# Memory features through GpSimd's queue, jobs picked by free banks, and another order of the four programs in the text

**Trace summary.** How to read it: one execution, slowest core, us unless ns; L and a number is a source line. 1 busy time by engine, 2 the same in 40 slices (tenths; PEclk the granted TensorE clock), 3 DMA queues, 4 the chain that set the end, 5 groups by cost and what they waited for, 6 DMA issues and landing times.

```text
span 723.5 us, 10399 instructions; the slowest of 8 cores (697.7 to 723.5 us)
## 1 busy us (share of the span) xinstructions
PE 659.4 (91%) x3562; PEld 317.2 (44%) x3562; DVE 392.2 (54%) x650; ACT 347.1 (48%) x543; POOL 41.2 (6%) x78
## 2 busy tenths in 40 slices
PE   2699999999997989999999998898889999999990
PEld 0244455443333655544445444444434444444440
DVE  1459732556656543454566477868786434334341
ACT  2246421035555524788745787887884322222220
POOL 6101011100000110000000000000000000000000
PEclk9999999999999999999999999999999999999995
DMA  8999603424245378366200010101799444443412
GB/s 185 226 257 303 112 19 73 76 36 81 38 88 138 49 130 143 66 120 136 42 19 12 2 40 5 38 0 41 166 226 228 156 158 159 149 158 138 155 59 69
DMA packets 18748, 77.68 MB, mean 107 GB/s; under 512 B 3112, under 2 KB 4328, under 8 KB 15088
## 3 DMA queue, kind: packets, MB, share of 16 engines
q0 software_dynamic: 8672, 43.82, 30.0%
q1 hardware_dynamic: 10000, 32.96, 13.6%
HBM read 94.08 MB, written 11.53 MB: 146 GB/s over the span
## 4 chain that ended last, share of the span: by engine, by line
PE 73%; DMA 9%; DVE 6%; ACT 4%; issue 3%; SPq 1%; POOL 1%; POOLq 0%; DVEq 0%; ACTq 0%
PE psd L1332 73%; DMA wq_r<-wti 3%; DMA xms_r<-xm 3%; DMA w_r<-wmk 2%; DMA qv_r<-qu_r 1%; DVE gA_r L1823 1%; ACT pmb_r L1773 1%; DVE acc_r L1823 1%; SPq L2287 1%; ACT rim_r L1782 1%; ACT V_r L1756 1%; DVE xm_r L1969 1%; DVE psd L2023 0%; DVE rim_r L1823 0%; ACT rim_r L1634 0%
## 5 line engine op out<-in xcount | busy, mean ns | idle before, releaser
L1332 PE MATMUL psd<-x_r,w_r 128*128 128x512 bf16 (+1 forms) x1152 | 237.1, 361 | 0.0
L1332 PEld LDWEIGHTS psd<-x_r,w_r 128*128 128x128 bf16 x1152 | 111.4, 98 | 114.3 <-issue 4.5
L1332 PE MATMUL psd<-wo_r,gA_r 128*128 128x512 bf16 x352 | 83.1, 379 | 0.1
L1792 ACT ACTIVATE junk_r<-xo_r 128x512 f32<-128x512 f32 x44 | 27.7, 629 | 113.9 <-DVE xo_r L1823 113.9
L1773 ACT ACTIVATE pmb_r<-psd 128x768 bf16<-128x768 f32 (+2 forms) x80 | 66.6, 872 | 7.6 <-PE psd L1332 6.5
L1823 DVE TENSOR_TENSOR xo_r<-psd,xo_r 128x512 f32<-128x512 f32 x44 | 30.3, 689 | 68.2 <-PE psd L1332 68.2
L1332 PE MATMUL psd<-x_r,wkv_r 128*128 128x512 bf16 (+1 forms) x192 | 41.6, 375 | 19.2 <-DMA wkv_r<-wkv 19.2
L1706 ACT ACTIVATE ze_r<-z_r 128x512 f32<-128x512 f32 (+1 forms) x48 | 28.4, 591 | 59.8 <-DVE z_r L1823 59.3
L1332 PEld LDWEIGHTS psd<-wo_r,gA_r 128*128 128x128 bf16 x352 | 34.3, 98 | 41.5 <-issue 0.6
L1332 PE MATMUL psd<-wo_r,gS_r 128*128 128x512 bf16 x176 | 45.2, 379 | 0.0
L1332 PE MATMUL psd<-wo_r,gM_r 128*128 128x512 bf16 x176 | 45.2, 379 | 0.0
(11 more groups left out here) (147 smaller groups left out, 812.5 us busy)
## 6 DMA issues: line engine op xcount, KB each, us to landing
w_r<-wti POOLq DMA_DIRECT2D x24, 512.0 KB, 6.6
xo_r<-xo SPq DMA_DIRECT2D x11, 1024.0 KB, 5.5
out<-xo_r SPq DMA_DIRECT2D x20, 512.0 KB, 3.2
xs_r<-xu POOLq DMA_DIRECT2D x8, 1024.0 KB, 29.9
wo_r<-wo POOLq DMA_DIRECT2D x4, 2048.0 KB, 19.8
w_r<-wmk POOLq DMA_DIRECT2D x8, 512.0 KB, 6.6
xs_r<-xu POOLq DMA_DIRECT2D x4, 768.0 KB, 49.5
wkv_r<-wkv POOLq DMA_DIRECT2D x4, 512.0 KB, 19.3
```

Of the source, the lines that this page charges most:

```text
L1332: return e.matmul(out, lhsT=l, rhs=r, start=s0, stop=s1, skip_group_check=True)
L1792: e.activation(out=M.t[R.ring("junk", n)][:, :], in_=x[:, c * 512:c * 512 + 512], func=AF.Square, accum_out=sv[:, c:c + 1]).then_inc(S["ac ...
```

**Timings so far.**

| what | value |
|---|---|
| median time | 723.62 us |
| profiled execution, its own time | 725.07 us |
| span of the trace (core 4) | 723.5 us |
| spans of cores 0 to 7 | 721.7, 701.6, 697.7, 706.6, 723.5, 702.2, 703.4, 704.6 us |
| core 3: its last four stores issued | from 701.12 us, for 1.89 us |
| TensorE (PE) busy, core 4 | 659.4 us (91%) |
| VectorE (DVE), ScalarE (ACT), GpSimd (POOL) busy | 54%, 48%, 6% |
| DMA in the chain of waits for the memory features | 2.6% of the span |

**Reference program.**

```python
h = rms_norm(x, g_in)
(c_q, c_kv, k_pe, z_mla, q_swa, k_swa, v_swa, z_swa, q_mem, z_mem) = split_cols(h @ w_in, IN_SIZES)
y_mla = mla_attention(c_q, c_kv, k_pe, g_q, g_kv, w_uq, w_ukv, cos, sin) * silu(z_mla)   # block-causal
y_swa = swa_attention(q_swa, k_swa, v_swa, sinks, rel_table) * silu(z_swa)               # window of 2 chunks
y_mem = memory_attention(q_mem, rms_norm(mem, g_mem), w_mem_kv) * silu(z_mem)            # 256 memory tokens
y = concatenate([y_mla, y_swa, y_mem]) @ w_out
out = rms_norm(x + y, norm_final)
```

**Patch.** Five things. (1) The four quarters of the memory features are issued on GpSimd's queue at one time, into four buffers with a semaphore each; before, SyncE issued each into the one buffer when the quarter before it had been used up. (2) The choice among the next jobs takes into account when enough PSUM banks are free. (3) `TUNE` has other values (how many jobs are looked at, where the memory features are called for, when results are copied by ScalarE) and a new one, `fill`: gate columns woven in with the banded attention. (4) The nest of branches is turned: before, program 0 stood first in the text, then 1, 2, 3; now 1, 2, 3, 0. (5) The last tile's four stores share a semaphore, and SyncE waits for it behind the whole nest, not inside each program. The search for places in SBUF may also try further seeds when the first does not fit.

```diff
-BEGIN, PARTED, LATE, MB_US, SWAP = 9.0, (8.0, 12.0, 12.0, 12.0), .2, 2.95, 6.0
-TUNE = ((10, 6, 1.2, 3, 7, 6, 1.0), (8, 0, 1.2, 3, 8, 6, 1.0), (10, 0, 2.6, 4, 5, 6, 1.0), (8, 2, 2.6, 4, 7, 6, 0.6))
+BEGIN, PARTED, LATE, MB_US, SWAP = 9.0, (12.0, 8.0, 12.0, 12.0), .2, 2.95, 6.0
+TUNE = ((14, 0, 1.2, 3, 8, 6, 1.0, 1), (8, 0, 1.2, 3, 8, 6, 1.0, 0), (10, 4, 2.6, 4, 5, 6, 0.3, 0), (8, 10, 2.6, 4, 7, 6, 0.6, 0))
...
-        self.ahead, self.mem, self.spread, self.nh, self.gates, self.late, self.copy = TUNE[role]
+        self.ahead, self.mem, self.spread, self.nh, self.gates, self.late, self.copy, self.fill = TUNE[role]
...
+    def banks_free(self, n):
+
+        c = [b for b in range(0, 8, n) if not any(self.held[b:b + n])]
+        return min([max(x[0] for x in self.empty[b:b + n]) for b in c], default=1e9)
...
-                t = max(self.now, j[2]() if j[2] else 0.0) + .4 * i
+                t = max(self.now, j[2]() if j[2] else 0.0, self.banks_free(j[4]) if len(j) > 4 else 0.0) + .4 * i
...
-        t = self.now
+        at = self.now
         for q in range(4):
-            s, d = self.buf("xms", [128, 4, 256], F32), "qtm" if q == 0 else self.buf("sqm", [128, 4, 256], BF16)
-            t = self.load("sp", t, ("xm", q), "xm", [s], 1, .5)
+            s = self.buf("xms_%d" % q, [128, 4, 256], F32)
+            self.load("pool", self.now, ("xm", q), "xm%d" % q, [s], 1, .5)
+        for q in range(4):
+            s, d, t = "xms_%d" % q, "qtm" if q == 0 else self.buf("sqm", [128, 4, 256], BF16), max(self.end["xm", q], at + 5.0 * q)
             for i in range(4):
-                self.put("dve", t, ("gm", q, i), on_vector_bf16(256), [s, "xm", "gv"])
+                self.put("dve", t + 1.2 * i, ("gm", q, i), on_vector_bf16(256), [s, "xm", "gv"])
...
-        M = self.weave(swa, z("qm", 0, 4))
+        f = self.fill
+        M = self.weave(swa, z("qm", 0, 4) + z("zA", 0, f))
         M.insert(len(M) - self.mem, J(0.0, "own", self.mem_in))
         M += z("zS", 0, 2)
-        M += self.weave(z("zS", 2, 4) + z("zA", 0, 1), mkv) + self.weave(z("zA", 1, self.gates), att)
+        M += self.weave(z("zS", 2, 4) + z("zA", f, f + 1), mkv) + self.weave(z("zA", f + 1, self.gates), att)
...
-                e = self.load("sp", e, ("st", i, j), "st%d_%d" % (i % SLOTS["xo"], j), [x] + (["xl_%d" % j] if last else []), 1, 1.0 / m)
+                e = self.load("sp", e, ("st", i, j), "stl" if last else "st%d_%d" % (i % SLOTS["xo"], j), [x] + (["xl_%d" % j] if last else []), 1, 1.0 / m)
...
-        if op[0] == "st":
+        if op[0] == "st" and R.landed[op][0] != "stl":
             w.wait_ge(R.landed[op][0], R.count[R.landed[op][0]])
...
-        with e.If_ne(role, 3):
-            with e.If_ne(role, 2):
-                with e.If_ne(role, 1):
-                    program(0)
+        with e.If_ne(role, 0):
+            with e.If_ne(role, 3):
+                with e.If_ne(role, 2):
+                    program(1)
                 with e.Else():
-                    program(1)
+                    program(2)
             with e.Else():
-                program(2)
+                program(3)
         with e.Else():
-            program(3)
+            program(0)
...
         by_role(e, "sp", program)
+
+        e.wait_ge(sems["stl"], 64)
```

More of the change, by code:

```diff
@@ L529, in mem_in @@
         self.buf("qtm", [128, 4, 256], BF16)
-        t = self.now
+        at = self.now
         for q in range(4):
-            s, d = self.buf("xms", [128, 4, 256], F32), "qtm" if q == 0 else self.buf("sqm", [128, 4, 256], BF16)
-            t = self.load("sp", t, ("xm", q), "xm", [s], 1, .5)
+            s = self.buf("xms_%d" % q, [128, 4, 256], F32)
+            self.load("pool", self.now, ("xm", q), "xm%d" % q, [s], 1, .5)
+        for q in range(4):
+            s, d, t = "xms_%d" % q, "qtm" if q == 0 else self.buf("sqm", [128, 4, 256], BF16), max(self.end["xm", q], at + 5.0 * q)
             for i in range(4):
-                self.put("dve", t, ("gm", q, i), on_vector_bf16(256), [s, "xm", "gv"])
+                self.put("dve", t + 1.2 * i, ("gm", q, i), on_vector_bf16(256), [s, "xm", "gv"])
             t1 = self.put("act", max(t, self.end.get(("foldm", q - 1), 0.0)), ("sqm", q), on_scalar(1024), [s, d])
-            t = max(self.end["gm", q, 3], t1)
             if q:
@@ L700, in P @@
             return (16 * columns(self.TQ[u]), lambda: self.proj(k, c, u),
-                    lambda: max(self.w_there(k, c), self.gate_there(k, c, u)), "own")
+                    lambda: max(self.w_there(k, c), self.gate_there(k, c, u)), "own", 1)
         def J(cost, s, f, *a):
@@ L732, in phase1 @@
         self.run(self.weave(qs, *side[:1]) if side else qs)
-        swa = [(1.5, lambda qb=qb, i=i: self.swa_a(qb, i), lambda qb=qb: self.end.get(("swaB", qb - 2), 1e9 if qb > 1 else 0.0), "swa")
+        swa = [(1.5, lambda qb=qb, i=i: self.swa_a(qb, i), lambda qb=qb: self.end.get(("swaB", qb - 2), 1e9 if qb > 1 else 0.0), "swa", 2)
                for qb in range(self.n) for i in range(len(self.band(qb)[4]))]
-        mkv = [(1.8, lambda k=k, c=c: self.mem_kv(k, c), lambda: self.end.get(("r", "m"), 1e9) - 1.5, "own")
+        mkv = [(1.8, lambda k=k, c=c: self.mem_kv(k, c), lambda: self.end.get(("r", "m"), 1e9) - 1.5, "own", 1)
                for k in ("mk", "mv") for c in range(4)]
-        att = [(1.0, lambda i=i: self.mem_a(i), lambda i=i: self.end.get(("memB", i - 2), 1e9 if i > 1 else 0.0), "mem")
+        att = [(1.0, lambda i=i: self.mem_a(i), lambda i=i: self.end.get(("memB", i - 2), 1e9 if i > 1 else 0.0), "mem", 2)
                for i in range(len(self.mems))]
-        M = self.weave(swa, z("qm", 0, 4))
+        f = self.fill
+        M = self.weave(swa, z("qm", 0, 4) + z("zA", 0, f))
         M.insert(len(M) - self.mem, J(0.0, "own", self.mem_in))
         M += z("zS", 0, 2)
-        M += self.weave(z("zS", 2, 4) + z("zA", 0, 1), mkv) + self.weave(z("zA", 1, self.gates), att)
+        M += self.weave(z("zS", 2, 4) + z("zA", f, f + 1), mkv) + self.weave(z("zA", f + 1, self.gates), att)
         later = [x for l in side[1:] for x in l]
@@ L770, in end @@
                 self.load_rest(u + 1, h, self.now)
-        l = [(c, begin, there, "rest"), (c, lambda: self.kvr(u, 1), None, "rest")]
+        l = [(c, begin, there, "rest", 2), (c, lambda: self.kvr(u, 1), None, "rest")]
         if u == self.no:
@@ L1237, in place @@
         near = {n: [m for m in names if not (span[m][1] + APART <= span[n][0] or span[n][1] + APART <= span[m][0])] for n in mine}
[L1238 to L1261, removed]
@@ new lines, in place @@
+        best = None
+        for seed in (3, 1, 2, 4, 5, 6, 7, 8):
+            if best is not None and best[3] <= SBUF1 - SBUF0:
+                break
+            rnd, good, mark = np.random.RandomState(seed), None, None
+            for trial in range(500):
+                if trial < 10:
+                    c = (1, 5, 20, 60, 200)[trial % 5] * 2.0
+                    g = {n: nbytes[n] ** (1 + trial // 5) * (span[n][1] - span[n][0] + c) for n in mine}
+                else:
+                    g = {n: good[n] * (rnd.uniform(.4, 2.5) if rnd.uniform() < .1 else 1.0) for n in mine}
+                at = dict(here)
+                for n in sorted(mine, key=lambda n: -g[n]):
+                    a = 0
+                    for lo, hi in sorted((at[m], at[m] + nbytes[m]) for m in near[n] if m in at):
+                        if lo - a >= nbytes[n]:
+                            break
+                        a = max(a, hi)
+                    at[n] = a
+                top = max(at[n] + nbytes[n] for n in at)
+                before = {n: [m for m in names if at[m] < at[n] + nbytes[n] and at[n] < at[m] + nbytes[m] and span[m][1] <= span[n][0]]
+                          for n in mine} if best is None or top <= SBUF1 - SBUF0 else {}
+                tight = sum(max(0.0, 8.0 - span[n][0] + max(span[m][1] for m in before[n])) for n in before if before[n])
+                key = (max(top, SBUF1 - SBUF0), tight)
+                if good is None or key < mark:
+                    good, mark = g, key
+                if best is None or key < best[0]:
+                    best = (key, at, before, top)
@@ L1714, in scalar @@
                 w.wait_ge("dve", tick["dve"]["foldm", q - 1])
-            e.activation(out=M.t["sqm" if q else "qtm"][:, :, :], in_=M.t["xms"][:, :, :], func=AF.Square).then_inc(S["act"], 1)
+            e.activation(out=M.t["sqm" if q else "qtm"][:, :, :], in_=M.t["xms_%d" % q][:, :, :], func=AF.Square).then_inc(S["act"], 1)
         elif k == "pm":
@@ L1968, in vector @@
             kc = 4 * q + i
-            e.tensor_scalar(out=M.t["xm"][:, kc, :], in0=M.t["xms"][:, i, :], scalar1=M.g_mem[:, kc:kc + 1], scalar2=None,
+            e.tensor_scalar(out=M.t["xm"][:, kc, :], in0=M.t["xms_%d" % q][:, i, :], scalar1=M.g_mem[:, kc:kc + 1], scalar2=None,
                             op0=mult).then_inc(S["dve"], 1)
@@ L2218, in gpsimd @@
```

(4 more changed lines are left out.)

**Predicted.** Core 4 was taken to set the time at 723.5 us; less 9.8 for the end and 4 for the middle gives 709.7, with core 3 ending near 709.5. Predicted 710 us, range 705 to 715.5.

**After the run.** Run time went down by 1.3%.

The changed kernel takes 714.67 us (median of 7 runs, 708.02 to 718.44); the kernel before, timed beside it, 724.11 us (7 runs). The ratio is 0.987, with a 95% interval of 0.9832 to 0.9908: 1.3% faster. The profiled execution took 713.38 us with a span of 711.8.

The account below looks back on a forecast made before the run.

Parts of the forecast that it names:

- The term for the end: End of core 4's program: the way out over the programs that follow, worth about 9.8 us with its program last.
- The term for the middle: Core 4, 200 to 260 us: four buffers, filler and picking by free banks give back 4 of TensorE's 7.4 idle us.
- The cap by core 3: Core 3, its program moved to where core 6's stood, ends near 709.5 us, capping the gain at about 14 us.
- The way to slower: Memory loads delay weights in GpSimd's queue, SBUF layout adds claims, core 3 gets the long way out: 728 us; slower 0.03.

**Why the prediction was right, and where it was off.**

**The main cause.** The gain comes from the order of the four programs in the text. The largest share of the work, on cores 0 and 4, used to have its program first, and on its way out each engine took three branches over the text of the others: on core 4 VectorE reached the first at 708.6 us and the barrier behind them at 720.7. With the program last these are gone. With the order alone changed, cores 0 and 4 became 8.9 us shorter in the mean; with all of the change but the order, the time was 724.09 us, 0.9987 of before (0.996 to 1.0015). The order is what the gain cannot be had without. Alone it gave 5.5 us of time (720.12 us, 0.9919 of before), because cores 3 and 7 then ended last. What the rest of the change added is that these two cores end earlier.

**The term for the end was right: 9.8 us.** It compared the time from the last store to the end on core 4 (12.5 us) with that on a core whose program was already last (2.7 us). After the change core 4 has 2.7. The reason given, that none of it is the store, was only partly right. SyncE did not begin its way out before 716.7 us, 5.7 us after the last store was issued, where the cores with their program last wait 2.4 (core 1: 698.9 to 701.3), and it then needed 6.5 us. So 3.3 of the 9.8 us stood in the wait for the stores. It doesn't follow that another place of that wait would win them: with the wait alone moved behind the nest the kernel took 0.9991 of before (0.9963 to 1.002), since VectorE and ScalarE then ended last, on their own way out. The late landing went away with the order too: on cores 0 and 4 the last stores landed 6.1 and 5.0 us after their issue before (core 4, core 0, median of the four), 3.0 and 3.2 with the wait alone moved, and 2.6 on both with the order alone changed. What delayed them is not shown.

**The term for the middle was mis-sized: 4 us forecast, and nothing of it clear of the noise at the end.** TensorE did get ahead in the middle. Between 180 and 265 us it waited 8.1 us in all on core 4 before:

```profile
PE psd L1332 <- ACT pw_r L1741: 3.8, 2, 2.6
PE psd L1332 <- DVE qtm_r L1823: 1.9, 1, 1.9
PE psd L1332 <- DMA w_r<-wmk: 1.7, 1, 1.7
PE psd L1332 <- DVE gS_r L1823: 0.7, 1, 0.7
```

and after only for one weight and two trifles:

```profile
PE psd L1345 <- DMA w_r<-wmk: 2.4, 1, 2.4
PE psd L1345 <- issue: 0.3, 2, 0.2
PE psd L1345 <- ACT ze_r L1719: 0.2, 1, 0.2
```

In these two executions that put core 4's TensorE 5.3 us ahead when its last latent attention step began (542.3 us for 547.6), and at its last instruction 1.5 us were left. Single executions scatter by some 4 us, so the means over all profiled kernels say more. On cores 0 and 4 this step began at 545.8 us in the mean of the three kernels with the old schedule (before, the order alone, the store wait alone) and at 542.0 in the five with the new one, 3.8 us ahead. The first of the last stores was issued at 706.9 us in the mean with the old schedule, and at 707.0 with the new one where these cores loaded all of their output weights: nothing is left. By the spans it is the same. With the order kept as before, the rest of the change gave cores 0 and 4 nothing (721.05 us in the mean, 720.9 with the wait alone moved). With the order turned, they average 713.35 us with the order alone and 710.6 with all of the change, but of these 2.75 us some 1.5 are within what the kernel before differs by beside the two (724.95 and 723.44 us in the mean).

The lead was given back at the fourth quarter of the output weights: on core 4 it landed at 563.1 us before, just as TensorE came to it (563.25), and at 559.9 after, while TensorE came at 557.8. It waited 2.5 us there, and its next 7 products took 3.19 us where the same 7 took 1.67 at the first quarter, 13 us earlier. With only half of that quarter loaded the kernel took 710.90 us, 0.9807 of before (0.9774 to 0.984): the wait is gone, the first of the last stores was issued at 703.8 us in the mean, and cores 0 and 4 average 708.3 us, 5.1 less than with the order alone beside the same kernel before. Making cores 2 and 6 load an eighth of theirs changed nothing on it (39.0 us from issue to landing for 39.4). Of the causes tried that leaves the core's own transfers; the load of cores 1, 3, 5 and 7 wasn't tried. Which of the four buffers, the filler and the choice by free banks gave the lead was not told apart. The prediction had followed the middle only to 260 us and added its gain to the end as if nothing lay between.

**The cap by core 3 was there with the order alone, and not with the change.** The forecast had core 3's program take over a long way out and end near 709.5 us, which would cap the gain at about 14. With the order alone cores 3 and 7 went from 707.2 to 716.4 us in the mean and set the time, 720.12: some 7 us later than forecast, in part because they also issued their last stores later (core 3 at 709.6 us for 703.0), which no run explains. In the whole change they end at 697.8, some 13 us ahead of cores 0 and 4. Core 3's last stores are issued 9.0 us earlier than before (694.0 for 703.0), because its own middle was replanned: with the old order kept, the rest of the change took cores 3 and 7 from 707.2 to 696.0. Core 3's way out, 5.8 us, is near the 6.5 forecast. The step that failed is that the other roles' schedules were taken to stay as they were.

**The way to slower did not come.** The forecast's case for it had the memory loads hold up the weights behind them in GpSimd's queue. On core 4 TensorE waited 2.4 us for memory weights between 180 and 265 us, for 1.7 before, which is 0.7 us more.

**The time.** Forecast 710 from a base of 723.6, a gain of 13.6; measured 9.4 between the two medians. That is about the term for the end alone (9.8 us); the 4 us of the middle are what is missing. That the time still fell inside the range was in part luck: with the order alone it was 720.12 us, above the range, and what brought it down was the earlier end of cores 3 and 7, which the forecast had not counted on. The time is that of the slower of cores 0 and 4: over 7 runs of the changed kernel they average 710.6 us, but the slower of the two 712.6; single cores lie between 705.8 and 716.9.

**What to carry to other kernels.**

When cores run different programs out of one text by branches, read the time from each core's last store to its end: the program of the core that ends last belongs where its engines fall through to the end, and whoever takes the bad place needs that much slack; here it took a new schedule for those cores as well. An engine's way out cannot be hidden by moving one wait of one engine, since all engines leave by the same branches. And a stretch that was sped up is worth what is left of it at the next transfer that was just in time before: follow the lead to the end, by TensorE's time at some later step and over more than one execution, before adding it to the sum.

**What was not expected of the hardware.**

Branches that compute nothing cost microseconds: on core 4 before, VectorE had 3.2, 4.6 and 4.3 us from each of its three to what came next, ScalarE 2.7, 5.3 and 4.1, and SyncE 0.5, 3.6 and 2.4. On the way in the same turn cost little here. In the changed kernel VectorE's first instruction came at 11.23 us for 8.78, but TensorE's first product at 13.05 for 13.35: before, the trace has it wait for the first weights, and after, for VectorE's first result, which came at about the same time.

In the changed kernel TensorE on core 4 stood still for 2.5 us before the last quarter of the weights, and its next 7 products took 3.19 us, at a granted clock of 0.50 of full speed, the lower of its two levels (1.2 of 2.4 GHz); window of that stretch:

```profile
560.27:563.46 3.19, 3.19 (x8) 1.22 (x8) 0.00 (x0) 0.53 (x2) 0.00 (x0) 0.50 0.43 164
```

In the run with lighter cores 2 and 6 it stood still for 2.2 us on core 0, and the next 7 took 1.67 at 1.00. So the wait did not always bring the clock down; where it did, it cost about 1.5 us more than its length.
